# Hybrid decoder step: h rejoined on VectorE among the first attention units, late query rotation behind the first maxima, mLSTM stores waited for one stage later

## Chip, core and metric

The program runs on one core of a Trainium2 chip. The metric is the device time of one execution in microseconds (us). The core has five engines with their own instruction streams: TensorE (PE in the rows; PEld is its weight load), VectorE (DVE), ScalarE (ACT), GpSimd (POOL) and SyncE (SP), which here issues nearly all DMA transfers. They wait for one another through semaphores.

## What is computed

The reference is one decoder layer for two groups of requests: a prompt of 512 positions and 8 sequences that decode 4 positions each, 544 rows in all. What bears on the change:

```python
h = rmsnorm(x, g_pre_mix) * (1.0 + sc_m) + sh_m
mq, mk, mv, mo, mi, mf, aq, akv, ag, ga, gb = split_in_proj(h @ w_in + b_in)
hm, new_m = mlstm(mq, mk, mv, mi, mf, mo, m_norm_w, *mstate)
q = rope(aq.reshape(B, T, A_HEADS, A_HEAD_DIM), pos)
...
mixed = jax.nn.sigmoid(ga) * (hm @ w_branch_m) + jax.nn.sigmoid(gb) * (ha @ w_branch_a)
```

`mlstm` is a matrix memory of 4 heads of 256x256; it returns the new states C and n, for the prompt and for each of the 8 sequences, as outputs. `ha` is sparse attention with 16 query heads in 4 groups, over compressed, selected and window keys. For the prompt of 512 positions the selected and the window branch both see all earlier keys. `h` is needed again, for the gates `ga` and `gb`, after the attention.

## The kernel before

The program is a sequence of stages, each a block in which every engine has its own code. At the end of a block all engines meet: the next stage's first instruction runs on no engine before the last engine is through with its code of this one, waits included. The stages around the change, in order:

- the prompt's mLSTM (`block_mlstm_prompt`). One head after the other; VectorE copies each head's state to `cout` and `nout`, SyncE stores them (`p_C`, `p_n`, semaphore `cst`), and its last instruction waits until all have landed.
- the decode mLSTM (`block_mlstm_decode`). A loop over the 8 sequences b. TensorE turns the old state, forms the state's increment, and does a piece of the output gate's product between (`gate_product`, ten units u of 512 columns by a row tile; unit 4 is the tile of the 32 decode rows). VectorE forms the new state (`c_new`, line 1329) and moves the gate product out of its bank (`evacuate`, line 1287; four partial sums for the 32 rows, line 271), which frees the bank for the next unit. In the first two steps it also takes the head statistics. SyncE loads the state two steps on and stores each new one; at its end it stores `s_n` and waits for all stores.
- the output stage of the mLSTM (`block_mlstm_out`), in which SyncE has no code.
- the attention's input stage (`block_attention_in`). There h is split into two rounded parts, `hat_rounded` and `ht_rounded`, and the second overwrites h. The last query columns stay behind as `q_late`, without their rotation.
- the prompt attention (`block_attention_prompt`). 36 units n: in each of four groups of heads one compressed unit and then, for each of four query tiles, a unit of the selected and one of the window branch. So unit 0 is compressed, units 1 and 2 have 128 keys, 3 and 4 256, 5 and 6 384, 7 and 8 512, and unit 9 is compressed again. In a unit TensorE makes the scores (`score`), VectorE the maxima (`largest`), ScalarE the exponentials, VectorE the weights and the scaling (`weights`, `scale`, of the unit before); TensorE turns the scaled weights two units later and multiplies them with the values three units later. The scores of a unit wait for the exponentials of the one before. Ahead of this VectorE rotates the late queries (`rotate`, lines 1417 to 1422, once for the four prompt tiles and once for the 32 decode rows), and TensorE turns them in five pieces, one beside each unit from the second. GpSimd puts h together again from its two parts (line 2131).

The order on each engine is the order in which the code is written; nothing is scheduled by a planner.

Of the kernel before, what the change touches and what calls it, by code (L numbers as in the profile page):

```python
# [22 lines left out]
ALU = mybir.AluOpType  # L23
# [3 lines left out]
P = 128  # L27
# [829 lines left out]
def block_mlstm_prompt(nc, s):  # L857

    a = s.args
    with ExitStack() as ctx:  # L860
# [7 lines left out]
        cout = sb("c_out", [P, 2, MD])  # L868
        nout = sb("n_out", [1, MD])
# [3 lines left out]
            "p_act_step", "p_pt_ready", "p_ktm_ready", "p_o_free", "p_c_stored", "p_c_copied")]  # L873
        block = ctx.enter_context(nc.Block())
# [3 lines left out]
        def _(sp):  # L878
# [6 lines left out]
            sp.wait_ge(cst, 32 * MH)  # L885
# [159 lines left out]
def block_mlstm_decode(nc, s):  # L1045
# [7 lines left out]
    with ExitStack() as ctx:  # L1053
# [35 lines left out]
        cload, cstore = [cin0, cin1], [st0, st1]  # L1089
        block = ctx.enter_context(nc.Block())  # L1090
# [8 lines left out]
        def _(sp):  # L1099
# [6 lines left out]
            sp.dma_start(norm_w, a["m_norm_w"][0].partition_broadcast(P)).then_inc(rows_in, 16)  # L1106
            for b in range(NB):
# [9 lines left out]
            sp.wait_ge(ncol, 2)  # L1117
            sp.dma_start(a["s_n"][0].rearrange("b h k -> (b h) k"), nout[:]).then_inc(nst, 16)
            sp.wait_ge(nst, 16)
            for p in range(2):  # L1120
                sp.wait_ge(cstore[p], 16 * (NB // 2))
# [118 lines left out]
        def _(dve):  # L1240
# [79 lines left out]
            for b in range(NB):  # L1320
# [7 lines left out]
                for h in range(MH):  # L1328
                    dve.scalar_tensor_tensor(cout[:, p, h], cin[p][:, h], s.decay[:, h, b:b + 1],
                                             s.ps[:, S_BANK(h), :].rearrange("p (v n) -> p v n", v=2),  # L1330
                                             ALU.mult, ALU.add).then_inc(cnew, 1)
                if b == 0:
# [10 lines left out]
                if EARLY + b < 2 * TILES:  # L1343
# [14 lines left out]
def block_mlstm_out(nc, s):  # L1358

    with ExitStack() as ctx:
# [6 lines left out]
        block = ctx.enter_context(nc.Block())  # L1368

# [689 lines left out]
def block_attention_prompt(nc, s):  # L2059
# [4 lines left out]
    with ExitStack() as ctx:  # L2064
# [18 lines left out]
        restored = sem("h_restored")  # L2083
# [43 lines left out]

        @block.gpsimd
        def _(pool):
            for n in range(KT):  # L2130
                pool.tensor_tensor(s.ht[:, n, 0:SEQ], s.hat_rounded[:, n, 0:SEQ], s.ht_rounded[:, n, 0:SEQ], ALU.add).then_inc(restored, 1)

        @block.tensor
        def _(pe):
# [71 lines left out]
            for n in range(N + WEIGH):  # L2206
                if n < N:
                    score(n)
                if 1 <= n <= R + 1:
                    turn_late_queries(n - 1)  # L2210
# [6 lines left out]
        def _(act):  # L2217
# [47 lines left out]
            for n in range(N + TURN):  # L2265
                if n < N:
                    exponent(n)
                if 1 <= n <= R + 1:
                    move_late_queries(n - 1)
# [4 lines left out]
        def _(dve):  # L2274
            link = Chain(dve, step)

            tmp = prob[:, HELD - 1, 0:2].rearrange("p a n -> p (a n)").rearrange("p (k t h d) -> p k t h d", k=4, t=PT_, h=2 * G)
            q = s.q_late[:].rearrange("p t (h d) -> p t h d", d=AD)
# [1193 lines left out]
```

## Time and profile before

| | |
|---|---|
| three runs | 1917.64, 1915.08 and 1918.59 us; median 1917.64 |
| the profiled execution | 1916.11 us |
| its span | 1914.4 us, of which 1.7 us of the time above lie outside |
| TensorE's mean granted clock | 0.947 of full speed |

The span is the time from the first to the last instruction that the profiler recorded. The times in the rows are microseconds from its start.
### The profile page before, as it was taken

What the parts mean: (1) busy time and instruction counts of PE and PEld (TensorE: products, weight loads), DVE (VectorE), ACT (ScalarE), POOL (GpSimd) and SP (SyncE); (2) the same over time, 40 slices, a digit from 0 to 9 for tenths busy, and PEclk for the clock granted to TensorE, in tenths of its full rate; (3) what the DMA queues carried; (4) which work ended last, traced back from release to release, by engine and by line L of the source; (5) the groups of instructions that cost most, each with busy time, mean ns of one, the idle gap of its engine ahead of it and who ended that gap; (6) DMA issues with size and microseconds to landing.
All of it is one profiled execution on the core that took longest, in us unless ns stands there. A gap on an engine that the chain in (4) does not pass through costs nothing. (4 is left out here: it accounts for less than half of the span.)

```text
span 1914.4 us, 35889 instructions
## 1 busy us (share of the span) xinstructions
PE 1744.3 (91%) x13471; PEld 1382.6 (72%) x13471; DVE 908.6 (47%) x1955; ACT 707.8 (37%) x1311; POOL 115.2 (6%) x258
## 2 busy tenths in 40 slices
PE   5999998896997988889999997999996999998998
PEld 2787455454776555568888885999974999997776
DVE  2320344557335777625555553522255444455454
ACT  2322021143211666624444444422142455555342
POOL 0000000000002000011222100000000111110000
PEclk8899999998998999989999997899997999998999
DMA  8554111373611320065666654222141233332122
GB/s 315 180 188 178 44 51 59 116 241 104 179 69 41 141 88 1 1 199 183 218 216 218 221 160 132 89 89 89 45 149 45 67 88 88 88 88 97 61 102 74
DMA packets 190513, 229.65 MB, mean 120 GB/s; under 512 B 22743, under 2 KB 143516, under 8 KB 190115
## 3 DMA queue, kind: packets, MB, share of 16 engines
q1 hardware_dynamic: 181454, 198.92, 32.0%
q0 software_dynamic: 8960, 29.37, 4.7%
q8 instruction: 68, 1.11, 0.2%
q14 instruction: 31, 0.25, 0.0%
HBM read 212.72 MB, written 23.85 MB: 124 GB/s over the span
## 5 line engine op out<-in xcount | busy, mean ns | idle before, releaser
L227 PE MATMUL ps<-h_high,up_split_weights 128*128 128x272 f32 x1408 | 235.9, 290 | 6.5 <-DVE h_low L215 6.5
L227 PEld LDWEIGHTS ps<-h_high,up_split_weights 128*128 128x128 f32 x1408 | 199.8, 190 | 6.6 <-issue 6.6
L227 PE MATMUL ps<-h_low,up_split_weights 128*128 128x272 f32 x704 | 146.0, 289 | 0.0
L1963 PE MATMUL ps<-dc_segments_fm,cmp_w_sb 64*128 64x128 f32 x2048 | 139.5, 280 | 0.3 <-DVE dc_segments_fm L2002 0.3
L1963 PEld LDWEIGHTS ps<-dc_segments_fm,cmp_w_sb 64*128 64x128 f32 x2048 | 122.5, 187 | 18.6 <-issue 18.6
L2975 PE MATMUL ps<-ffn_out_split_weights,ffn_out_split_lhs 128*128 128x512 f32 x528 | 127.9, 401 | 1.5 <-DVE ffn_out_split_lhs L3042 1.5
L2975 PEld LDWEIGHTS ps<-ffn_out_split_weights,ffn_out_split_lhs 128*128 128x128 f32 x528 | 99.9, 191 | 35.3 <-issue 9.2
L227 PEld LDWEIGHTS ps<-h_low,up_split_weights 128*128 128x128 f32 x704 | 111.6, 190 | 0.0
L227 PE MATMUL ps<-h_high,branches_split_weights 128*128 128x272 f32 x512 | 89.7, 296 | 7.1 <-DVE h_low L215 7.1
L2056 POOL DMA_DIRECT2D weights<-in_cache_cmp_kv x112 | 60.2, 538 | 433.3 <-issue 433.3
L1947 PE MATMUL ps<-ident_sb,weights 128*128 128x128 f32 x512 | 82.7, 298 | 2.8 <-ACTq L2576 2.5
L170 DVE TENSOR_TENSOR up_split_weights<-weights,up_split_weights 128x2048 fp32r<-128x2048 f32 x22 | 50.4, 2292 | 72.7 <-ACT up_split_weights L163 72.7
L227 PEld LDWEIGHTS ps<-h_high,branches_split_weights 128*128 128x128 f32 x512 | 75.5, 196 | 7.3 <-DVE branches_split_weights L2856 7.2
L2230 ACT ACTIVATE prob<-ps,minus_max 128x128 f32<-128x128 f32 (+3 forms) x128 | 65.9, 526 | 39.1 <-DVE minus_max L2289 39.1
L163 ACT CAST up_split_weights<-weights 128x2048 fp32r<-128x2048 f32 x22 | 41.9, 1903 | 94.7 <-DMA weights<-in_w_up 79.1
L2289 DVE TENSOR_REDUCE minus_max<-ps 128x1 f32<-128x128 f32 (+3 forms) x128 | 54.2, 483 | 43.9 <-PE ps L2166 43.7
L2856 DVE TENSOR_TENSOR branches_split_weights<-weights,branches_split_weights 128x2048 fp32r<-128x2048 f32 x16 | 36.7, 2292 | 75.9 <-ACT branches_split_weights L2827 75.9
L2584 ACT COPY k_turned<-ps 128x512 f32<-128x512 f32 x80 | 44.7, 588 | 75.1 <-PE ps L2467 75.1
L1947 PEld LDWEIGHTS ps<-ident_sb,weights 128*128 128x128 f32 x512 | 62.4, 152 | 12.6 <-issue 4.9
L1138 PE MATMUL ps<-weights,h_fm 128*128 128x512 f32 x128 | 62.4, 637 | 8.7 <-PEq L860 3.7
L2180 PE MATMUL ps<-ident_sb,prob 128*128 128x128 f32 (+1 forms) x384 | 57.6, 288 | 11.5 <-ACT prob_turned L2255 10.2
L2002 DVE COPY dc_segments_fm<-ps 128x512 f32<-128x512 f32 x64 | 44.0, 687 | 50.7 <-PE ps L1947 48.9
(543 smaller groups left out, 3476.8 us busy)
## 6 DMA issues: line engine op xcount, KB each, us to landing
slc_pages<-in_cache_slc_kv SPq DMA_DIRECT2D x256, 128.0 KB, 2.3
weights<-in_cache_cmp_kv POOLq DMA_DIRECT2D x112, 256.0 KB, 3.8
weights<-in_w_in SPq DMA_DIRECT2D x13, 2048.0 KB, 8.6
weights<-in_w_up SPq DMA_DIRECT2D x44, 512.0 KB, 4.5
ada_rest_weights<-in_w_ada SPq DMA_DIRECT2D x16, 1024.0 KB, 7.7
mlstm_fm_then_residual<-in_state_C SPq DMA_DIRECT2D x8, 1024.0 KB, 6.2
out_s_C<-c_new SPq DMA_DIRECT2D x8, 1024.0 KB, 9.1
win_rows<-in_cache_win_kv SPq DMA_DIRECT2D x16, 512.0 KB, 4.3
```

Of the source, the lines that this page charges most:

```text
L170: dve.tensor_tensor(self.rounded[:, s, 1, :], raw, self.rounded[:, s, 0, :], ALU.subtract).then_inc(self.ready, 1)
L227: last = pe.matmul(out(half), a[:, k, c0:c0 + P], b[:, k, half * HALF:(half + 1) * HALF], start=k == 0 and n == 0, stop=k == KT - 1 and n ...
L1138: last = pe.matmul(s.ps[0:rows(t), O_BANK(u), :], s.ht[:, k, cols(t)], ring.view(c)[:, k, :], start=k == 0, stop=k == KT - 1)
L1947: last = pe.transpose(self.bank(v)[:, P * pg:P * (pg + 1)], source(first + pg)[:, 256 * kv + P * gp:256 * kv + P * (gp + 1)], self.s.ident[:])
L1963: last = pe.matmul(out[:, :, self.wide * h:self.wide * (h + 1)], s.w1[AD * o:AD * (o + 1), kv, at].rearrange("p a e -> p (a e)"), self.xt[ ...
L2002: copy(self.xt[:, u % 2, :, gp, at:at + per], self.bank(v).rearrange("p (s n) -> p n s", n=STRIDE)).then_inc(done, 1)
L2056: eng.dma_start(pages[:, pg, :], cache[0, bass.ds(page, 1)].rearrange("o n x g d -> (o n) (x g d)")).then_inc(loaded, 16)
L2180: last = pe.transpose(s.ps[0:width, T_BANK(q), P * at:P * (at + 1)], held(n, piece)[:, width * j:width * (j + 1)], s.ident[:])
L2230: act.activation(held(n, piece), s.ps[:, S_BANK(piece), 0:keys(n)], ACT.Exp, bias=nmax[:, n % 2, piece, 0:1], accum_out=sums[:, n % HELD, ...
L2289: dve.tensor_reduce(nmax[:, n % 2, piece, 0:1], bank[:, 0:keys(n)], X, ALU.max, negate=True).then_inc(maxed, 1)
L2584: act.copy(kT[:, (v // 2) % 2, v % 2, :], s.ps[:, 6 + v % 2, :]).then_inc(k_moved, 1)
L2975: last = pe.matmul(s.ps[0:rows(t), t, :], x[:, k, cols(t)], w[:, k, :], start=k0 + k == 0 and term == 0, stop=k0 + k == ktiles - 1 and ter ...
```

## The change

Four edits, all in the order of instructions or in the place of a wait.

1. SyncE no longer waits for the prompt states' stores at the end of their stage; it does so in the next stage, after that stage's first loads. The buffers `c_out` and `n_out` are kept so long.
2. In the decode mLSTM the store of `s_n` is issued ahead of the loop over the sequences, and the waits for all stores go to SyncE in the output stage.
3. In the second step of the decode loop VectorE moves out gate unit 4 ahead of the head statistics.
4. In the prompt attention h is put together by VectorE, one of eight tiles in each of the units 0 to 7, and the late queries are rotated (the same twelve instructions, now in a function `rotate_late_queries`) behind the scaling of unit 0; their five pieces are turned one unit later.

```diff
@@ block_mlstm_prompt @@
                 sp.dma_start(a["p_n"][0, 0, h:h + 1, :], nout[:]).then_inc(cst, 16)
-            sp.wait_ge(cst, 32 * MH)
...
@@ block_mlstm_decode @@
             sp.dma_start(norm_w, a["m_norm_w"][0].partition_broadcast(P)).then_inc(rows_in, 16)
+            sp.wait_ge(s.heads_stored, 32 * MH)
+            sp.wait_ge(ncol, 2)
+            sp.dma_start(a["s_n"][0].rearrange("b h k -> (b h) k"), nout[:]).then_inc(nst, 16)
             for b in range(NB):
...
-            sp.wait_ge(ncol, 2)
-            sp.dma_start(a["s_n"][0].rearrange("b h k -> (b h) k"), nout[:]).then_inc(nst, 16)
-            sp.wait_ge(nst, 16)
-            for p in range(2):
-                sp.wait_ge(cstore[p], 16 * (NB // 2))
...
@@ block_mlstm_decode @@
+                if EARLY + b == PT_:
+                    evacuate(EARLY + b)
                 if b == 0:
                     link(statistics((0, 1)))
...
-                if EARLY + b < 2 * TILES:
+                if EARLY + b < 2 * TILES and EARLY + b != PT_:
                     evacuate(EARLY + b)
...
@@ block_mlstm_out @@
+        @block.sync
+        def _(sp):
+            n_stored, even_stored, odd_stored = s.states_stored
+            sp.wait_ge(*n_stored)
+            sp.wait_ge(*even_stored)
+            sp.wait_ge(*odd_stored)
...
@@ block_attention_prompt @@
-        @block.gpsimd
-        def _(pool):
-            for n in range(KT):
-                pool.tensor_tensor(s.ht[:, n, 0:SEQ], s.hat_rounded[:, n, 0:SEQ], s.ht_rounded[:, n, 0:SEQ], ALU.add).then_inc(restored, 1)
...
-                if 1 <= n <= R + 1:
-                    turn_late_queries(n - 1)
+                if 2 <= n <= R + 2:
+                    turn_late_queries(n - 2)
...
-                if 1 <= n <= R + 1:
-                    move_late_queries(n - 1)
+                if 2 <= n <= R + 2:
+                    move_late_queries(n - 2)
...
+            def restore(k):
+
+                dve.tensor_tensor(s.ht[:, k, 0:SEQ], s.hat_rounded[:, k, 0:SEQ], s.ht_rounded[:, k, 0:SEQ], ALU.add)
...
-                dve.wait_ge(restored, KT)
                 dve.wait_ge(weighed, whole_before(n + 1))
...
                 if 1 <= n < N + 1:
                     weights(n - 1)
                     scale(n - 1)
+                if n == 1:
+                    rotate_late_queries()
+                if n < KT:
+                    restore(n)
```

VectorE's order at the start of the prompt attention before: the end of the rotation (lines 1421 and 1417 to 1422) and the first two of the first maxima's groups (2294 to 2296).

```order
L1422 TENSOR_TENSOR weights<-prob 128x32x8
L1417 TENSOR_TENSOR prob<-weights,mlstm_fm_then_residual 32x64
L1418 TENSOR_TENSOR prob<-weights,mlstm_fm_then_residual 32x64
L1419 TENSOR_TENSOR prob<-weights,mlstm_fm_then_residual 32x64
L1420 TENSOR_TENSOR prob<-weights,mlstm_fm_then_residual 32x64
L1421 TENSOR_TENSOR weights<-prob 32x8x8
L1422 TENSOR_TENSOR weights<-prob 32x8x8
L2294 TENSOR_REDUCE minus_max<-ps 128x4
L2295 TENSOR_SCALAR minus_max<-minus_max 128x4
L2296 TENSOR_TENSOR prob<-ps,minus_max 128x124
```

And after the change: the last of the four groups of first maxima (2301 to 2303), the first sum of h (2288), the maxima of unit 1 (2296), weights and scaling of unit 0 (2314 to 2329), and then the rotation (1424 and on; the lines are numbered anew).

```order
L2301 TENSOR_REDUCE minus_max<-ps 128x4
L2302 TENSOR_SCALAR minus_max<-minus_max 128x4
L2303 TENSOR_TENSOR prob<-ps,minus_max 128x124
L2288 TENSOR_TENSOR h_fm<-attention_fm_rounded,h_fm_rounded 128x512
L2296 TENSOR_REDUCE minus_max<-ps 128x1 x4
L2314 TENSOR_REDUCE sums<-prob 128x16
L2320 TENSOR_SCALAR alpha<-sums 128x16
L2321 RECIPROCAL alpha<-alpha 128x16
L2322 TENSOR_TENSOR alpha<-alpha,branch_gates 128x16
L2329 TENSOR_TENSOR prob<-prob,alpha 128x124 x4
L1424 TENSOR_TENSOR prob<-weights,mlstm_fm_then_residual 128x256
L1425 TENSOR_TENSOR prob<-weights,mlstm_fm_then_residual 128x256
```

The rotation has moved behind the first scaling, and a sum of h stands between the maxima of units 0 and 1.

VectorE's order in the second step of the decode loop before: the new state, the head statistics (`head_stats`, `head_mean_var`), and the moving out of the gate product.

```order
L1329 SCALAR_TENSOR_TENSOR c_new<-mlstm_fm_then_residual,decay,ps 128x512 x4
L1295 BN_STATS head_stats<-qk_fm 128x6 x8
L1299 BN_AGGR head_mean_var<-head_stats 128x2 x8
L1287 TENSOR_TENSOR output_gates<-ps,v_and_ones 32x512
L271 TENSOR_TENSOR output_gates<-ps,output_gates 32x512 x3
L1273 TENSOR_SCALAR v_of_sequence<-v_of_heads,w_of_sequence 128x256
L1274 TENSOR_TENSOR q_of_sequence<-qk_fm,dec_row 128x256
```

After the change, in the same place:

```order
L1327 SCALAR_TENSOR_TENSOR c_new<-mlstm_fm_then_residual,decay,ps 128x512 x4
L1285 TENSOR_TENSOR output_gates<-ps,v_and_ones 32x512
L271 TENSOR_TENSOR output_gates<-ps,output_gates 32x512 x3
L1293 BN_STATS head_stats<-qk_fm 128x6 x8
L1297 BN_AGGR head_mean_var<-head_stats 128x2 x8
L1271 TENSOR_SCALAR v_of_sequence<-v_of_heads,w_of_sequence 128x256
L1272 TENSOR_TENSOR q_of_sequence<-qk_fm,dec_row 128x256
```

The two groups for the gate product stand ahead of the two groups of statistics.

SyncE's end of the decode mLSTM before, with its waits: the last state stores, a weight load, the store of n, and the end of the stage.

```order
L1113 DMA out_s_C<-c_new 128x8x256
L1113 DMA out_s_C<-c_new 128x8x256 [waits d_c_new] x2
L124 DMA weights<-in_w_in 128x8x512 [waits d_o_done]
L1118 DMA out_s_n<-n_out_rows 32x256 [waits d_n_col]
L1053 UNCONDITIONAL_BRANCH [waits d_stored1,d_stored0,d_n_stored]
L1478 UNCONDITIONAL_BRANCH [waits barrier_Pool_Activation_PE_DVE_SP_release]
```

After the change, from the last state stores to the end of the output stage:

```order
L1116 DMA out_s_C<-c_new 128x8x256
L1116 DMA out_s_C<-c_new 128x8x256 [waits d_c_new] x2
L124 DMA weights<-in_w_in 128x8x512 [waits d_o_done]
L1052 UNCONDITIONAL_BRANCH
L1370 UNCONDITIONAL_BRANCH [waits barrier_Pool_Activation_PE_DVE_SP_release]
L1361 UNCONDITIONAL_BRANCH [waits d_stored1,d_stored0,d_n_stored]
L1485 UNCONDITIONAL_BRANCH [waits barrier_Pool_Activation_PE_DVE_SP_release]
```

The store of n is gone from here (it stands right behind the stage's first loads, with a wait for `d_n_col` and `p_c_stored`), the stage ends without a wait for a store, and the waits for the three store semaphores stand in the next stage.

## Rows read from the trace of the kernel before

**Rows 1.** The page's first part: busy time, share of the span and instructions of each engine.

```profile
PE 1744.3 (91%) x13471; PEld 1382.6 (72%) x13471; DVE 908.6 (47%) x1955; ACT 707.8 (37%) x1311; POOL 115.2 (6%) x258
```

**Rows 2.** SyncE's waits, 250 to 460 us: total us, times, longest.

```profile
SPq L1111 <- PE ps L1152: 77.3, 6, 29.1
...
SPq L860 <- DMA out_p_n<-n_out: 1.4, 1, 1.4
...
SPq L1121 <- DMA out_s_C<-c_new: 2.8, 1, 2.8
...
SPq L1053 <- DMA out_s_n<-n_out_rows: 6.3, 1, 6.3
```

**Rows 3.** Timeline, prompt mLSTM's end: start, us, what, [idle before, releaser].

```profile
323.81 0.33 SPq L884 DMA_DIRECT2D out_p_n<-n_out  x1
...
326.02 8.80 PE L1138 MATMUL ps<-weights,h_fm 128*128 128x512 f32 x16 [3.71 <-PEq L860]
```

**Rows 4.** Timeline, end of the decode mLSTM and start of the output stage.

```profile
441.89 1.21 DVE L1305 TENSOR_TENSOR output_gates<-output_gates,v_and_ones 32x1024 f32<-32x1024 f32 x1
...
447.29 5.06 PE L1402 MATMUL ps<-ident_sb,output_gates 128*128 128x128 f32 x32 [14.72 <-PEq L1053]
```

**Rows 5.** Timeline, first steps of the decode loop.

```profile
346.10 7.11 PE L1138 MATMUL ps<-weights,h_fm 128*128 128x512 f32 x16 [1.82 <-DVE output_gates L1287]
...
368.87 1.06 PE L263 MATMUL ps<-weights,h_fm 128*32 128x512 f32 x8
...
369.70 2.70 DVE L1295 BATCH_NORM_STATS2 head_stats<-qk_fm 128x6 f32<-128x256 f32 x8
...
373.11 0.68 DVE L1287 TENSOR_TENSOR output_gates<-ps,v_and_ones 32x512 f32<-32x512 f32 x1
...
373.83 2.13 DVE L271 TENSOR_TENSOR output_gates<-ps,output_gates 32x512 f32<-32x512 f32 x3
...
376.10 6.53 PE L1138 MATMUL ps<-weights,h_fm 128*128 128x512 f32 x8 [3.20 <-DVE output_gates L271]
...
389.98 3.70 PE L1138 MATMUL ps<-weights,h_fm 128*128 128x512 f32 x8
```

**Rows 6.** Busy time of each engine by stretches, granted clock, DMA.

```profile
376.10:383.00 6.90, 6.90 (x13) 3.17 (x14) 3.25 (x7) 0.00 (x0) 0.00 (x0) 0.58 0.30 108
...
640.00:660.00 20.00, 17.89 (x126) 9.92 (x124) 16.27 (x46) 15.50 (x44) 0.00 (x0) 1.00 0.60 211
```

**Rows 7.** Timeline, start of the prompt attention.

```profile
607.54 10.93 POOL L2131 TENSOR_TENSOR h_fm<-attention_fm_rounded,h_fm_rounded 128x512 f32<-128x512 f32 x8 [606.94 <-POOLq L1437]
...
607.78 1.97 PE L2166 MATMUL ps<-kc_prompt,qT_prompt 64*128 64x31 f32 x32
...
609.24 1.48 DVE L1419 TENSOR_TENSOR prob<-weights,mlstm_fm_then_residual 128x256 f32<-128x256 f32 x1
...
619.00 0.27 DVE L2294 TENSOR_REDUCE minus_max<-ps 128x4 f32<-128x124 f32 x1
...
622.00 0.61 PE L2158 MATMUL ps<-causal_add,identity_bf 128*128 128x128 bf16 x4 [12.25 <-DVE prob L2296]
...
625.61 0.88 DVE L2322 TENSOR_TENSOR prob<-prob,alpha 128x124 f32<-128x124 f32 x4
...
626.95 0.37 ACT L2230 ACTIVATE prob<-ps,minus_max 128x128 f32<-128x128 f32 x1 [1.26 <-DVE minus_max L2289]
```

**Rows 8.** Instructions by line: ns min/median/max, first and last start.

```profile
L1417 DVE TENSOR_TENSOR attention_bias<-q_tm,mlstm_fm_then_residual x2: 214/316/419, 581.1 to 583.3; 128x256 f32<-128x256 f32 x1, 32x64 f32<-32x64 f32 x1
...
L1422 DVE TENSOR_TENSOR q_tm<-attention_bias x2: 206/312/418, 582.9 to 584.1; 128x256 f32<-128x256 f32 x1, 32x64 f32<-32x64 f32 x1
...
L1801 DVE TENSOR_TENSOR h_fm_rounded<-h_fm,attention_fm_rounded x8: 680/682/685, 457.5 to 465.7; 128x512 fp32r<-128x512 f32 x8
```

**Rows 9.** Timeline, the maxima of units 4 and 7.

```profile
635.82 1.42 DVE L2289 TENSOR_REDUCE minus_max<-ps 128x1 f32<-128x256 f32 x4 [0.75 <-PE ps L2166]
...
648.54 2.48 DVE L2289 TENSOR_REDUCE minus_max<-ps 128x1 f32<-128x512 f32 x4 [0.67 <-PE ps L2166]
```

More of the change, by code:

```diff
@@ L867, in block_mlstm_prompt @@
         vw = sb("v_weighted", [P, PT_, MD])
-        cout = sb("c_out", [P, 2, MD])
-        nout = sb("n_out", [1, MD])
+        cout, nout = s.c_out, s.n_out
         den = sb("den", [P, 2])
@@ L873, in block_mlstm_prompt @@
             "p_act_step", "p_pt_ready", "p_ktm_ready", "p_o_free", "p_c_stored", "p_c_copied")]
+        s.heads_stored = cst
         block = ctx.enter_context(nc.Block())
@@ L1089, in block_mlstm_decode @@
         cload, cstore = [cin0, cin1], [st0, st1]
+        s.states_stored = [(nst, 16), (st0, 16 * (NB // 2)), (st1, 16 * (NB // 2))]
         block = ctx.enter_context(nc.Block())
@@ L2082, in block_attention_prompt @@
             "moved", "weighed", "step", "copied")]
-        restored = sem("h_restored")
         block = ctx.enter_context(nc.Block())
@@ L2275, in _, with rotate_late_queries @@
             link = Chain(dve, step)
-            tmp = prob[:, HELD - 1, 0:2].rearrange("p a n -> p (a n)").rearrange("p (k t h d) -> p k t h d", k=4, t=PT_, h=2 * G)
-            q = s.q_late[:].rearrange("p t (h d) -> p t h d", d=AD)
-            link(rotate(dve, link, s.rope, tmp, q[:, 0:PT_, :, 0:ROPE], q[:, 0:PT_, :, ROPE:2 * ROPE], P, range(PT_), 2 * G))
-            rotate(dve, link, s.rope, tmp, q[0:DEC, PT_:TILES, :, 0:ROPE], q[0:DEC, PT_:TILES, :, ROPE:2 * ROPE], DEC, [PT_], 2 * G) \
-                .then_inc(q_ready, 1)
+            def rotate_late_queries():
+                tmp = prob[:, HELD - 1, 0:2].rearrange("p a n -> p (a n)").rearrange("p (k t h d) -> p k t h d", k=4, t=PT_, h=2 * G)
+                q = s.q_late[:].rearrange("p t (h d) -> p t h d", d=AD)
+                link(rotate(dve, link, s.rope, tmp, q[:, 0:PT_, :, 0:ROPE], q[:, 0:PT_, :, ROPE:2 * ROPE], P, range(PT_), 2 * G))
+                rotate(dve, link, s.rope, tmp, q[0:DEC, PT_:TILES, :, 0:ROPE], q[0:DEC, PT_:TILES, :, ROPE:2 * ROPE], DEC, [PT_], 2 * G) \
+                    .then_inc(q_ready, 1)
+            def restore(k):
+                dve.tensor_tensor(s.ht[:, k, 0:SEQ], s.hat_rounded[:, k, 0:SEQ], s.ht_rounded[:, k, 0:SEQ], ALU.add)
             def largest(n):
@@ L3357, in program @@
                 s.hdec = mb("h_dec", [DEC, MH, MD])
+                s.c_out = mb("c_out", [P, 2, MD])
+                s.n_out = mb("n_out", [1, MD])
                 block_mlstm_in(nc, s)
```

## The prediction

> **What bounds the kernel now.** The page says that TensorE is busy for 91% of the span [rows 1], so time can only come from stretches in which it stands still or runs at its lower clock. I went through TensorE's timeline for idle stretches over a microsecond, then asked the waits and the timeline at the four of them that lie where the diff has edits. The waits of SyncE between 250 and 460 us show three that end on a store: 1.4 us at the end of the prompt mLSTM, and 2.8 and then 6.3 us at the end of the decode mLSTM [rows 2]. All engines pass the end of a stage together, so each of these can hold everybody. The timelines there show it: TensorE stands for 3.71 us ahead of 326.02 [rows 3] and for 14.72 us ahead of 447.29, with VectorE done at 441.89 + 1.21 = 443.10 [rows 4]. In the second step of the decode loop TensorE stands for 3.20 us behind VectorE [rows 5], and at the start of the prompt attention for 12.25 us behind the last of the first maxima [rows 7].
>
> **A: end of the prompt mLSTM.** Removed is SyncE's wait for the last store. SyncE is through with issuing it at 323.81 + 0.33 = 324.14, waits 1.4 us, and TensorE begins at 326.02 [rows 2, 3], so the passage from the last engine's end to the next stage's first work takes 326.02 - 324.14 - 1.4 = 0.48. Without the wait work begins at about 324.6: 1.4 us. The wait for the store now stands ahead of the decode loop on SyncE, long after the store has landed; behind it are the store of n and the loop's transfers, of which more under C. Then there is the clock. After the 3.71 us of standing, the sixteen passes of the first gate product took 8.80 us; after a stand of 1.82 us the same sixteen took 7.11 [rows 3, 5]. So the stand costs up to 1.7 us more. The new stand is 3.71 - 1.4 = 2.3 us, between 1.82, after which the pace was the full one, and 3.20, after which the granted clock was 0.58 and eight passes took 6.53 [rows 5, 6]. Bounds 0 and 1.7; with the new stand between the two I take half, 0.9. A is 2.3, between 1.4 and 3.1.
>
> **B: the second decode step.** VectorE now moves the 32-row sum out (0.68 + 2.13 us, from 373.11 to 375.96) ahead of the head statistics, which began at 369.70. The product that it moves is finished at 368.87 + 1.06 = 369.93, so it starts there and takes the same 2.85: the bank is free at 372.8 and not at 375.96 [rows 5]. TensorE has its other work until about 372.9 (376.10 less the 3.20 of idle time), so the stand of 3.2 us shrinks to nothing: 3.1. The product that follows then finds the clock still up: its eight passes take 3.70, as in the next step at 389.98, and not 6.53, which is 2.8 more [rows 5, 6]. The statistics are now late by 2.9 us, but all that reads them comes several steps later. Behind them VectorE's next state update comes at the time it had, while TensorE needs it only after a whole product more. B is 5.9; if the clock falls all the same it is 3.1.
>
> **C: end of the decode mLSTM.** The small store of n went out behind a 2 MB weight load, and SyncE waited 6.3 us for it, until 447.29 - 0.48 = 446.8 [rows 2, 4]. It is now issued ahead of the loop, where SyncE's longest wait of the stage, 29.1 us, covers its issue [rows 2]; the first transfer of the loop, next on SyncE, is not late. The stage then ends with VectorE at 443.10, and the next begins 0.48 later: 447.29 - 443.58 = 3.7. The waits for the state stores move to SyncE in the output stage, where SyncE has nothing else. SyncE's wait for them, 2.8 us, was over where the 6.3 began, at 446.8 - 6.3 = 440.5, before that stage even starts [rows 2, 4]; covered. If the last of them came later, the output stage still lasts over 6 us and would hide it.
>
> **D: start of the prompt attention.** Today VectorE rotates the late queries first, beside GpSimd's eight sums: an instruction over 128x256 takes 1.48 us there [rows 7], the same instruction in the stage before took 0.42, and the whole rotation of 12 instructions ran there from 581.1 to 584.1 + 0.2 = 584.3, 3.2 us [rows 8]. So the first maxima start at 619.00, though the scores were there at 607.78 + 1.97 = 609.75 at the latest.
> After the change the maxima start at about 609.0 to 609.75 (the first of four groups is scored half way) and take 622.00 - 619.00 = 3.0 as now. TensorE scores unit 1 at about 612.2, not 622.00. VectorE puts the first tile of h together (0.68, [rows 8]) while it would wait for that. From the start of unit 1's scores to the end of scaling unit 0 it takes 625.61 + 0.88 - 622.00 = 4.5, until 616.7. Then come the rotation, 3.2, and the second sum, 0.68, until 620.6. Now the maxima of unit 2 start; ScalarE's first exponential of that unit follows 0.3 us behind, at about 620.9, where it now starts at 626.95 [rows 7]: 6.0 gained. Six sums are left, one in each of the units 2 to 7, 0.68 each. VectorE idles 0.75 to 0.67 us for the scores of units 4 to 7 [rows 9], where the sums of units 3 to 6 come to stand, so these just fit; if none fits, the six cost 6 x 0.68 = 4.1. The rotated queries are turned one unit later than now; each turn has the same size, except that the small last one falls beside a longer unit. I count 0.2 for both. D is 5.8, with 1.9 if nothing fits and 7 if the first maxima start at 609.0 and TensorE is at its full clock.
>
> A rule weighed here. The Trainium skill ("Perfetto Trace Analysis", section Optimizing Scalar/DVE Operations) says that moving work between GpSimd and VectorE might not help, because they share an SBUF port. By it the two orders would do the same work one after the other, and D would be what is left when VectorE's share is counted in full. In rows that is: VectorE worked ahead of the maxima for 619.00 - 607.5 = 11.5 (it began with GpSimd, [rows 7]) and would now be late by a rotation and eight sums, 3.2 + 8 x 0.68 = 8.6, so D would be 2.9. The trace bears out the first half of it (1.48 against 0.42) and not the second, because VectorE's stands in these units are filled.
>
> **The sum.** 2.3 + 5.9 + 3.7 + 5.8 = 17.7 us against the profiled execution's 1916.11: 1898.4. The median of the three runs shown is 1.5 above the profiled execution, which makes 1899.9; I say 1899. A change within 0.2% (3.8 us) is about what cannot be told from none. Nothing in the diff touches what comes after the prompt attention, and each later stage starts when the one before it ends, so the gain should come through whole.
>
> **Rivals.**
> *The sums and the rotation are exposed (chance 0.16).* D is 1.9 to 2.9, the total 14.3, the time 1902. For it: the cover ahead of units 4 to 7 exceeds a sum by 0.07 us at most, or falls short of it by 0.01. Against: the scaled weights go out ahead of the sum, so that only the next maxima can be late.
> *The clock falls all the same (0.12).* A is 1.4 and B 3.1, the total 14.0, the time 1902. For it: 2.3 us of standing is left in A. Against: in B no stand is left.
> *A wait for a load takes C's place (0.06).* The attention's input stage starts 3.7 us nearer to the weight load that SyncE issued last in the decode stage. If it had to wait for it, C would be gone: 14.0 left, 1902. For it: the n store had to wait behind that load. Against: the stage begins with weights that were loaded much earlier.
> *The clock stays down in the prompt attention (0.04), slower than before.* One long stand becomes two short ones, at about 610 to 612 and 616 to 620, and behind them short products with VectorE and ScalarE between them. At the lower level each microsecond of TensorE's work costs another. TensorE works 17.89 of 20 us between 640 and 660 [rows 6]; the gain of 17.7 is used up if the clock stays down for 17.7 / 0.89 = 20 us longer than now, and if it stays down for 25 us longer the time is 1920. Against: the mean clock of that stretch is 1.00 today, with the same waits in it. The Trainium skill ("TensorE: Matmul & The Clock Gate", section A second HAM failure mode: psum-queue depth-cycling) has this rule: many small stands between groups of products make the clock swing between its levels. That the trace's 1.00 is from just such a stretch speaks against it here.
>
> **Range and chances.** The forecast with its bounds (A 1.4 to 3.1, D 4 to 7) has 0.62 and reaches from 1896 to 1902; the three middle rivals lie at 1902, two of them together at 1905. Later stages have stands of their own, after which the clock may fall earlier or later when all shifts by 18 us; for that I add some microseconds on both sides: 1893.5 to 1905.5. Faster by over 0.2%: 0.93; within it 0.04; slower 0.03.
>
> **What would show it.** TensorE's stand at the start of the decode mLSTM falls from 3.71 to about 2.3, that of 3.20 in its second step is gone and the product behind it takes 3.7; the stand ahead of the output stage falls from 14.72 to about 11; in the prompt attention the stand of 12.25 falls to about 2.3, with a second one of 3 to 4 us behind unit 2's scores, and unit 8 starts about 6 us earlier against the stage's start. GpSimd has no sums. The prediction is wrong if the sums make every unit up to the seventh longer, if SyncE's waits come back under another name, or if the granted clock after 612 stays at 1.2 GHz for over 20 us.

## The result

The changed kernel took 1900.82 us (median of five runs, 1896.07 to 1904.77) against 1917.64 of the kernel before (five runs, the three shown earlier and two more): a ratio of 0.9915, 95% interval 0.9899 to 0.9932. Run again later (below) it took 1897.19, ratio 0.9900 [0.9885, 0.9914]. The prediction was 1899, with a range of 1893.5 to 1905.5.

The profiled execution of after took 1904.77 us, 11.3 less than that of before, although the four places of the change gain 17.6 us in the same trace. (A stand is a stretch in which TensorE has no work; a pass is one of its products over 512 columns.) So there are two things to read: whether each place gained what was forecast, and where some 6 us went.

The page's first part and SyncE's waits between 250 and 460 us, of after:

```profile
PE 1750.1 (92%) x13471; PEld 1389.6 (73%) x13471; DVE 904.9 (48%) x1963; ACT 707.9 (37%) x1311; POOL 104.5 (5%) x250
```

```profile
SPq L1108 <- DVE n_out_rows L1278: 14.1, 1, 14.1
...
SPq L1361 <- PEq L1361: 7.4, 1, 7.4
SPq L1052 <- PEq L1052: 6.8, 1, 6.8
```

TensorE's busy time has *grown* from 1744.3 to 1750.1 [rows 1] with the same number of products: it waits less, and works longer at its lower clock (mean granted clock 0.944, before 0.947). SyncE has no wait for a store left (compare [rows 2]); at the ends of the decode mLSTM (L1052) and of the output stage (L1361) it now waits for the other engines. L1108 is the new wait ahead of the loop, of 14.1 us, and what is queued behind it came in time: the loop's later steps take 44.04 us as before (table below).

The timeline of after at the four places, and at the output stage:

```profile
324.42 0.33 SPq L884 DMA_DIRECT2D out_p_n<-n_out  x1
...
325.27 8.80 PE L1136 MATMUL ps<-weights,h_fm 128*128 128x512 f32 x16 [2.34 <-PEq L860]
...
369.25 0.68 DVE L1285 TENSOR_TENSOR output_gates<-ps,v_and_ones 32x512 f32<-32x512 f32 x1 [0.22 <-PE ps L263]
...
369.97 2.13 DVE L271 TENSOR_TENSOR output_gates<-ps,output_gates 32x512 f32<-32x512 f32 x3
...
372.02 2.69 DVE L1293 BATCH_NORM_STATS2 head_stats<-qk_fm 128x6 f32<-128x256 f32 x8
...
372.24 3.67 PE L1136 MATMUL ps<-weights,h_fm 128*128 128x512 f32 x8
...
435.15 1.21 DVE L1303 TENSOR_TENSOR output_gates<-output_gates,v_and_ones 32x1024 f32<-32x1024 f32 x1
...
436.67 6.40 PE L1409 MATMUL ps<-ident_sb,output_gates 128*128 128x128 f32 x32 [10.83 <-PEq L1052]
...
445.36 3.41 PE L263 MATMUL ps<-weights,h_fm 128*32 128x512 f32 x16 [1.69 <-PEq L3309]
...
600.80 0.29 DVE L2301 TENSOR_REDUCE minus_max<-ps 128x4 f32<-128x124 f32 x1 [2.22 <-PE ps L2167]
...
603.68 0.68 DVE L2288 TENSOR_TENSOR h_fm<-attention_fm_rounded,h_fm_rounded 128x512 f32<-128x512 f32 x1
...
603.82 0.61 PE L2159 MATMUL ps<-causal_add,identity_bf 128*128 128x128 bf16 x4 [2.16 <-DVE prob L2303]
...
608.23 0.42 DVE L1424 TENSOR_TENSOR prob<-weights,mlstm_fm_then_residual 128x256 f32<-128x256 f32 x1
...
611.41 0.67 DVE L2288 TENSOR_TENSOR h_fm<-attention_fm_rounded,h_fm_rounded 128x512 f32<-128x512 f32 x1
...
611.54 1.12 PE L2145 MATMUL ps<-ident_sb,weights 128*128 128x128 f32 x4 [2.70 <-DVE weights L1429]
...
612.32 0.37 ACT L2231 ACTIVATE prob<-ps,minus_max 128x128 f32<-128x128 f32 x1 [5.30 <-DVE minus_max L2296]
```

Read them against [rows 3, 4, 5 and 7]: the stands of 3.71, 3.20, 14.72 and 12.25 us are now 2.34, none, 10.83 and 2.16 with a second one of 2.70. Behind the stand of 2.34 the sixteen products still take 8.80. Behind that of 10.83 they take 6.40, where it was 5.06 [rows 4].

Stage lengths follow, each from the first TensorE instruction of one stage in the timeline to that of the next; "before" and "after" were profiled twice (the second time as an experiment, below).

| stage, us | before | before again | after | after again |
|---|---|---|---|---|
| start to the prompt mLSTM | 256.37 | 257.73 | 258.56 | 252.34 |
| prompt mLSTM | 69.65 | 69.70 | 66.71 | 67.02 |
| decode mLSTM to its third step | 60.85 | 60.86 | 54.88 | 53.19 |
| third step to the last | 44.05 | 44.04 | 44.04 | 44.04 |
| last step to the output stage | 16.37 | 16.36 | 12.48 | 12.47 |
| output stage, and on to the first products of split parts | 11.02 | 11.02 | 13.58 | 13.59 |
| prompt attention, first nine units | 52.34 | 52.38 | 46.01 | 45.96 |
| its other units | 190.14 | 189.08 | 189.38 | 189.39 |
| decode attention | 349.16 | 349.81 | 353.04 | 354.03 |

The attention's split products (149.1 us) and all later stages differ by less than 0.7 us each. The profiled pair adds up: 17.6 of the four places, less 2.6 in the output stage and on, 3.9 in the decode attention and 2.2 ahead of the prompt mLSTM (which varies by more between the two profiles of after), plus 1.6 in the prompt mLSTM beside its stand and 0.8 in the other units, makes 11.3. So what was given back lies in stages in which the change alters nothing that TensorE, VectorE or ScalarE does; in the output stage it adds waits on SyncE, which end before the other engines do (L1361 above). The granted clock goes with it; after, the output stage and on, and the decode attention (behind the length stand the busy times of PE, PEld, DVE, ACT and POOL; PEclk is the third number from the end):

```profile
436.67:450.25 13.58, 10.41 (x56) 7.48 (x57) 6.11 (x18) 10.96 (x20) 0.00 (x0) 0.67 0.44 153
...
834.77:1187.81 353.04, 328.22 (x4081) 272.85 (x4081) 173.97 (x525) 157.21 (x283) 52.72 (x99) 0.90 0.60 189
```

The same two stretches of before:

```profile
447.29:458.31 11.02, 7.67 (x57) 5.93 (x57) 6.11 (x18) 8.99 (x18) 0.00 (x0) 0.87 0.23 57
849.95:1199.11 349.16, 322.50 (x4080) 268.02 (x4081) 173.82 (x525) 157.08 (x283) 52.61 (x99) 0.93 0.60 191
```

VectorE's and ScalarE's work in the decode attention is the same to 0.2 us; TensorE's has grown by 5.7 at 0.90 in place of 0.93.

### The profile page after: what moved, and what is told of

Its sections match the earlier page's. It is cut to its first block and busy times, and to the rows that moved or that the text cites. A ratio compares the mean times of both kernels' runs of the same rounds, so it can differ in the third digit from the quotient of the medians.

```text
span 1903.1 us, 35879 instructions
## 1 busy us (share of the span) xinstructions
PE 1750.1 (92%) x13471; PEld 1389.6 (73%) x13471; DVE 904.9 (48%) x1963; ACT 707.9 (37%) x1311; POOL 104.5 (5%) x250
## 5 line engine op out<-in xcount | busy, mean ns | idle before, releaser
L227 PEld LDWEIGHTS ps<-h_high,branches_split_weights 128*128 128x128 f32 x512 | 75.5, 196 | 7.3 <-DVE branches_split_weights L2866 7.2
L2181 PE MATMUL ps<-ident_sb,prob 128*128 128x128 f32 (+1 forms) x384 | 58.0, 289 | 11.3 <-ACT prob_turned L2256 9.6
L1550 PE MATMUL ps<-qT_prompt_rounded,attention_fm_rounded 128*128 128x512 f32 x160 | 65.3, 408 | 1.5 <-DVE h_fm_rounded L1808 1.5
```

Source lines behind the costliest of these rows:

```text
L227: last = pe.matmul(out(half), a[:, k, c0:c0 + P], b[:, k, half * HALF:(half + 1) * HALF], start=k == 0 and n == 0, stop=k == KT - 1 and n ...
L1550: last = pe.matmul(s.ps[:, t, :], x[:, kt, cols(t)], w, start=kt == 0 and term == 0, stop=kt == KT - 1 and term == 2)
L2181: last = pe.transpose(s.ps[0:width, T_BANK(q), P * at:P * (at + 1)], held(n, piece)[:, width * j:width * (j + 1)], s.ident[:])
```

## The experiments

The theory at the start: each edit gains what its own place shows, by the prediction's steps; in D the gain comes from taking eight sums from GpSimd, beside which VectorE is slow. The rivals: D's gain comes from the order (maxima ahead of the rotation) and not from GpSimd; the gain is not a sum of four, since the clock takes part of it back elsewhere.

### Without edit 4, and edit 4 alone

The first is the kernel after with the prompt attention of before; the second is before with the prompt attention of after (all that the diff shows under `block_attention_prompt`).

> The change without its fourth edit: the prompt attention starts as before, with the rotation first and h put together on GpSimd. If each edit gives its own gain and they add up, the first nine units take 52.3 us again (46.0 in the changed kernel), TensorE stands for about 12.3 us behind unit 0, and the time is about 6.3 us above the changed kernel's: 1907. If the first three edits give nothing that lasts (their gain is taken back by the clock or by a later wait), it is about as slow as before, 1915 or more.

> The kernel before with the fourth edit alone. If the edits add up, the first nine units take 46.0 us and the time falls by about 6.3 us to about 1911; the three stands in the mLSTM stages are as before (3.7, 3.2 and 14.7 us). If the gain at the start of the attention only came with the shift of the stages ahead of it, the nine units take over 50 us and the time stays within 2 us of 1917.

Measured: 1907.2 us, ratio 0.9949 [0.9936, 0.9963], without it; 1910.18, 0.9969 [0.9956, 0.9981], with it alone. The nine units take 52.62 and 47.15 us, and the stages of the mLSTM are in the second as in before. The two halves, 0.0051 and 0.0031, make 0.0082 of the 0.0085 measured for all four edits. D is worth about 6 us by itself. The 47.15 us are 1.15 more than expected: TensorE's work in the nine units takes 39.02 us there at a granted clock of 0.78, and 36.24 at 0.85 in after.

### What in edit 4 gains

GpSimd's sums back at the start, rotation late:

```diff
+        @block.gpsimd
+        def _(pool):
+            for n in range(KT):
+                pool.tensor_tensor(s.ht[:, n, 0:SEQ], s.hat_rounded[:, n, 0:SEQ], s.ht_rounded[:, n, 0:SEQ], ALU.add).then_inc(restored, 1)
...
-                if n < KT:
-                    restore(n)
```

> The changed kernel, but GpSimd puts h together, all eight tiles at the start of the attention, while VectorE takes the first maxima first and rotates late. Theory of order (the gain is that the first maxima no longer stand behind the rotation): TensorE restarts about 2.2 us behind unit 0's scores, as in the changed kernel, and the nine units take 46 us or up to 1 us less, since VectorE has no sums. Theory of contention (the gain is that VectorE and GpSimd no longer hold each other up): the rotation falls beside the last third of GpSimd's sums, takes 5 to 8 us in place of 3.2 and the scaling of unit 0 up to 4 us more, and the nine units take 48 to 52 us.

And the rotation ahead of the maxima, the sums on VectorE tile by tile (the pieces of the late queries turned from unit 1 again):

```diff
+            rotate_late_queries()
             for n in range(N + WEIGH + 1):
...
-                if n == 1:
-                    rotate_late_queries()
```

> The changed kernel, but with the rotation ahead of the first maxima as before; VectorE still puts h together tile by tile. Theory of order: most of the gain goes, the nine units take 49 to 52 us. Theory of contention: the rotation takes 3.2 us where it took 11.5, the first maxima start at about 3.3 us after the stage's start and TensorE restarts at about 6.3 us (4.4 in the changed kernel, 14.5 before), but there is no second stand behind unit 2's scores, so that the nine units take 44 to 46 us, up to 2 us less than in the changed kernel.

Measured: 1899.63 us, ratio 0.9922 [0.9905, 0.9939], nine units 48.51, with the sums on GpSimd; 1895.14, 0.9891 [0.9876, 0.9907], nine units 43.56, with the rotation first. The timeline of the first (sums on GpSimd, rotation late):

```profile
596.79 8.58 POOL L2138 TENSOR_TENSOR h_fm<-attention_fm_rounded,h_fm_rounded 128x512 f32<-128x512 f32 x7
...
597.24 0.83 DVE L2308 TENSOR_SCALAR minus_max<-minus_max 128x4 f32<-128x4 f32 x1
...
602.11 0.61 PE L2165 MATMUL ps<-causal_add,identity_bf 128*128 128x128 bf16 x4 [4.33 <-DVE prob L2309]
...
606.75 0.42 DVE L1424 TENSOR_TENSOR prob<-weights,mlstm_fm_then_residual 128x256 f32<-128x256 f32 x1
```

Beside GpSimd the bound on the maxima, an instruction over 128x4, takes 0.83 and then three times 0.67 us, where after has 0.17; the four groups take 5.1 us in place of 3.0, and TensorE stands for 4.33 in place of 2.16. The rotation begins when GpSimd is through (596.79 + 8.58 = 605.37) and is at its full pace, 0.42. So the time of the theory of contention came true (48 to 52 us), but not its step: the maxima were slowed and not the rotation. GpSimd's sums cost time in both orders, at the rotation in before and at the maxima here. The Trainium skill says of this ("SBUF — State Buffer", section SBUF: two separate sides) that the pair of ports which the two share is an exclusive lock for a whole instruction, not a split bandwidth; the waits, each shorter than a sum (8.58 / 7 = 1.23), agree with it. Which ports the slowed instruction takes, no run here shows.

The timeline with the rotation first:

```profile
597.12 0.43 DVE L1424 TENSOR_TENSOR prob<-weights,mlstm_fm_then_residual 128x256 f32<-128x256 f32 x1 [0.80 <-PEq L1444]
...
600.31 0.27 DVE L2301 TENSOR_REDUCE minus_max<-ps 128x4 f32<-128x124 f32 x1
...
603.32 0.61 PE L2159 MATMUL ps<-causal_add,identity_bf 128*128 128x128 bf16 x4 [3.92 <-DVE prob L2303]
...
606.58 0.61 PE L2159 MATMUL ps<-causal_add,identity_bf 128*128 128x128 bf16 x4 [0.45 <-ACT prob L2231]
```

Without GpSimd the whole rotation takes 600.31 - 597.12 = 3.2 us, most of it while VectorE would wait for the first scores anyway (2.22 us in after), and the second stand is gone (0.45 in place of 2.70). The nine units are even below the 44 to 46 us of the theory of contention. So the theory of order fell as the reason for after's gain. The order does count as long as GpSimd's sums stay where they were: there the late rotation gains 52.34 - 48.51 = 3.8 us, since the maxima lose 5.1 - 3.0 = 2.1 us to the sums and the rotation lost 619.00 - 607.5 - 3.2 = 8.3 [rows 7]. Without the sums it costs 46.01 - 43.56 = 2.45.

### Rotation first, and the sums spread

```diff
+            SUMS = {0: 0, 7: 2, 10: 1, 11: 3, 16: 4, 19: 6, 20: 5, 25: 7}
...
-                if n < KT:
-                    restore(n)
+                if n in SUMS:
+                    restore(SUMS[n])
```

> As the run with the rotation first, but only the first sum of h stays in unit 0; the other seven stand in units 7, 10, 11, 16, 19, 20 and 25, where VectorE idles. If the sums of the units 1 to 7 are covered, as the prediction took them to be, the first nine units take 43.6 us as in the run with the rotation first, and the time is the same, 1895. If they are exposed behind the maxima (VectorE shows almost no idle time in units 4 to 7 of that run), up to six times 0.68 us come off: the nine units take down to 39.5 us, and the time is between 1891 and 1894.

Measured: 1895.58 us, ratio 0.9886 [0.9869, 0.9903]; the nine units take 43.69. Taking six sums out of the first units changes nothing there: they were covered, as the prediction said. This and the run with the rotation first can't be told apart; both beat before by 1.1%.

### Without edit 3

The kernel after, with gate unit 4 moved out behind the statistics again; run twice.

```diff
-                if EARLY + b == PT_:
-                    evacuate(EARLY + b)
...
-                if EARLY + b < 2 * TILES and EARLY + b != PT_:
+                if EARLY + b < 2 * TILES:
```

> The kernel after, without edit 3 alone (gate unit 4 is moved out behind the head statistics again). By the prediction's own step B (stand and clock both) the stand of 3.20 us in the second decode step comes back, the eight passes behind it take 6.5 us in place of 3.67, the part of the decode loop from its first product to the third step goes from 54.9 to 60.8 us, and the time is that of the kernel after plus 6: about 1907. By the rival (only the stand counts, and the clock falls somewhere else anyway) that part grows by 3.1 us and the time is about 1904.

> The kernel after without edit 3, once more, one profile. If a stand of 3.20 us in the second step lowers the clock only behind the longer stand at the start of the stage, the eight passes behind it take 3.7 us again. If it is chance from execution to execution, they may take 6.5 us.

Measured: 1900.33 us, ratio 0.9927 [0.9906, 0.9948], and in the one execution measured again 1904.72. The time alone does not settle it (1897.43 to 1908.15). The traces do. TensorE in the first profile:

```profile
323.28 7.10 PE L1136 MATMUL ps<-weights,h_fm 128*128 128x512 f32 x16 [2.34 <-PEq L860]
...
371.66 3.67 PE L1136 MATMUL ps<-weights,h_fm 128*128 128x512 f32 x8 [3.20 <-DVE output_gates L271]
```

and in the second, of the very same kernel:

```profile
325.21 8.80 PE L1136 MATMUL ps<-weights,h_fm 128*128 128x512 f32 x16 [2.34 <-PEq L860]
...
375.29 6.39 PE L1136 MATMUL ps<-weights,h_fm 128*128 128x512 f32 x8 [3.20 <-DVE output_gates L271]
```

The stand of 3.20 us comes back in both, and edit 3 is what takes it away. The first profile fits the rival: the part to the third step takes 56.29 us, 3.1 more than in after's second profile, taken beside it (53.19, below). The medians differ by 3.1 too (1900.33 against 1897.19), but their intervals overlap (0.9906 to 0.9948 and 0.9885 to 0.9914). The second fits step B: 60.71 us, 5.83 more than the 54.88 of after's first profile, which had the same 8.80 at its start. So neither holds of every execution, and the theory of the second expectation, that the longer stand at the start is to blame, fell: that stand is 2.34 in both. The two profiles are from two chips, so the chip is not excluded as a reason; the six executions of the first, all on one chip, spread over 10 us by themselves.

### After and before again

> The kernel after, unchanged. In its first profile the output stage took 8.69 us (7.59 in before), the passage to the split 4.89 (3.43) and the decode attention 353.0 (349.2), with lower granted clocks. If the clock of these stages differs from execution to execution by chance, at least one of the three is back within 0.5 us of before, or the decode attention is off 353.0 by over 1 us, and the median is 1897 to 1903. If the change itself lowers the clock there, all three repeat within 0.5 us, and what the four edits gained is given back by some 7 us in every execution.

> The kernel before, unchanged, one profile. If lengths of stages that the change does not touch differ by chance, the decode attention is off its 349.2 us by over 1 us, at a granted clock that differs from 0.93, and the stages with the edits repeat (69.65, 60.85 and 52.34 us). If they are fixed for a kernel, the decode attention repeats within 0.5 us.

Measured: 1897.19 us (1895.69 to 1900.08), ratio 0.9900 [0.9885, 0.9914]; and 1917.14 in the one execution of before. TensorE in after's second profile:

```profile
319.36 7.11 PE L1136 MATMUL ps<-weights,h_fm 128*128 128x512 f32 x16 [2.34 <-PEq L860]
...
429.06 6.37 PE L1409 MATMUL ps<-ident_sb,output_gates 128*128 128x128 f32 x32 [10.83 <-PEq L1052]
```

The start runs at the full pace this time (8.80 in the first profile), the output stage is slow again, and the decode attention, at 354.03, differs by 0.99 from the first: at the bound that I had set, so not decided for that stage. The output stage repeats to 0.01 us. Before's decode attention, 349.81 in its second profile, is 0.65 off the first, between the two bounds that I had set: not decided either. Its stages with the edits repeat to 0.05 us.

### Edits 1, 2 and 3, each alone on the kernel before

Their diffs are those of the section on the change, one edit at a time.

> The kernel before with edit 1 alone (the wait for the prompt states' stores moved into the next stage). Both theories expect the stand at the start of the decode mLSTM at 2.3 us in place of 3.7. If it is the longer stand there that also brings the fall of the clock in the second step (the run without edit 3 had a stand of 3.20 us there and no fall), the first sixteen passes take 7.1 us, the eight behind the stand of 3.20 take 3.7, the part to the third step 56.3 us in place of 60.85, and the time is about 1911. If a stand of 3.20 us lowers the clock by itself, the eight passes take 6.5, the part 59 to 61 us, and the time is 1914 to 1916.

> The kernel before with edit 3 alone (gate unit 4 moved out ahead of the statistics). By the prediction's step B the part from the decode mLSTM's first product to the third step falls by 5.9 us, from 60.85 to 54.9, with the stand of 3.7 us and 8.80 us for sixteen passes ahead of it as before, and the time is about 1911. If the fall of the clock only moves to another place of the same part, that part falls by 3.1 us to 57.7, and the time is about 1914.

> The kernel before with edit 2 alone (the store of n ahead of the loop, the waits for the states' stores in the output stage). Both theories expect the passage from the last step to the output stage at 12.5 us in place of 16.4. If the shorter stand leaves the clock as it was, the output stage stays at 7.6 us and the passage behind it at 3.4, and the time is 3.9 us under before: about 1913. If the shorter stand brings the later fall of the clock that the kernel after showed in its profiles (8.7 and 4.9 us), 2.5 us of it are given back at once, and the time is about 1915.5.

| edit alone | median us | ratio | start of the decode mLSTM: stand, 16 products | second step: stand, 8 products | output stage and on |
|---|---|---|---|---|---|
| 1 | 1915.51 | 1.0007 [0.9993, 1.0021] | 2.35, 7.11 | 3.20, 3.67 | 13.59 |
| 3 | 1913.42 | 0.9988 [0.9974, 1.0001] | 3.71, 8.58 | none, 3.67 | 13.59 |
| 2 | 1913.16 | 0.9985 [0.9975, 0.9995] | 3.71, 8.61 | 3.20, 6.68 | 11.18 |

Each edit moves its own stand as forecast. Edit 1 alone took the fall in the second step away with it, as its first theory said (56.29 us for the part to the third step), and yet its time is that of before, where the other theory had it: in its profile 4.56 + 1.35 us are gained up to the third step, and 2.57 are lost in the output stage and on, another 1.56 in the attention's split products behind it. Edit 3 alone gains 0.0012 x 1916 = 2.3 us in place of the 5.9 expected, with an interval that includes none: the part to the third step takes 56.36 us, between the two theories (the third product of sixteen passes took 8.80 there), 4.5 are gained and 2.57 lost in the output stage and on. Edit 2 alone gains 3.89 in its place, and its output stage and passage stay at 11.18 us, as its first theory said; its time, 0.9985, fits both theories within the interval.

The profiles of all fourteen executions put side by side show a pattern in the output stage, which nothing here tests. It and the passage behind it take 11.0 to 11.2 us in the five in which the clock had fallen in the second step (6.39 to 6.68 for eight products); of the nine in which it had not, seven have 13.6. The two others (without edit 4; rotation first with the sums spread) take 11.2 and have had 8.80 us for the third product of sixteen passes; so has edit 3 alone, with 13.6.

## Why the prediction was right, step by step

**A, 2.3 us.** The wait was worth what was said: 3.71 - 2.34 = 1.37 against 1.4. The clock term, 0.9 as half of 1.7, was none in the profiled execution (8.80 behind the stand of 2.34), where the prediction's rival had it. Over the nine profiles with this stand the sixteen products took 7.1 in seven; in two of those the third product of sixteen passes paid the 1.7 instead. That leaves 5 of 9 without a loss, or 0.9 on the mean; the five profiles with 3.71 have all paid. The half was right as a mean by luck: it was put midway between two rows, and the runs show all or nothing from one execution to the next. One of the two rows does not hold either. The stand of 1.82 us, after which the pace was "the full one", stands ahead of that third product in all fourteen profiles, and in four of them the product took 8.80.

**B, 5.9 us.** 60.85 - 54.88 = 5.97: VectorE moved the sum out from 369.25 to 372.10, the stand is gone, and the eight products take 3.67 [rows 5]. The statistics, now behind, delayed nobody. But of the 5.9, 2.8 was clock, and this part need not stay. In five of the seven profiles with edit 3 the output stage and the passage behind it are 2.56 us longer. The step that failed is "the gain should come through whole". It failed some 60 us on, in the mLSTM's own output stage and in the attention's input, which the prediction had not named; in the profiled pair another 3.9 us went in the decode attention, one of the later stages for which I had widened the range.

**C, 3.7 us.** 16.37 - 12.48 = 3.89; the stage ends with VectorE at 435.15 + 1.21 = 436.36 and the next begins 0.31 later (0.48 assumed). The weight load did not take the place of C: the split products behind the passage take 149.1 us as before.

**D, 5.8 us.** 52.34 - 46.01 = 6.33 at unit 9. Counted from the stage's first product (599.38 in after, 607.47 in before), the first exponentials of unit 2 come 6.54 us earlier, with 6.0 forecast; the second stand is 2.70, with 3 to 4 forecast. The reason given holds too: sums beside VectorE's work were the cost, and the spread sums show that beside the later units they are covered. By the rule of the Trainium skill that I weighed ("Perfetto Trace Analysis", section Optimizing Scalar/DVE Operations: a move between the two engines might not help) D would have been 2.9; the trace shows 6.33, with the rotation no longer slowed and the sums where VectorE would stand. What I took over unexamined from the change was the late rotation, which costs 2.45.

**The sum.** The four places gained 1.4 + 6.0 + 3.9 + 6.3 = 17.6 in the profiled execution, against 17.7, and 6.3 of it, net, went in other stages. Put together by the means over profiles, 1.4 + 0.9 + 3.1 + 2.8 + 3.9 + 6.3 = 18.4 less 2.56 x 5/7 = 1.8 makes 16.6. The mean of the ten runs of after, 1899.25, is 16.8 under the mean of the 58 runs of before that stand beside the experiments, 1916.05. This was worked out afterwards, and the decode attention isn't in it, so it proves nothing. The prediction took nothing off for losses behind the four places. In the profiled pair these made the gain 11.3; that the median comes within 2 us of 1899 all the same is in part luck.

**Open.** What decides in an execution whether a stand of 2.34 or 3.20 us is followed by the lower clock is not shown: the same kernel does both. One thing goes with it. In the first 6 us of the prompt mLSTM, over 60 us ahead of the stand of 2.34, the granted clock was 0.76 or 0.77 in the two profiles with 8.80 behind that stand, 0.52 in the two in which the third product paid, and 0.50 in four of the five that paid nothing (0.72 in the fifth). With that clock the stage ahead is some 1.5 us shorter (66.7 against 68.2 to 68.3 us), so that stage and product together take 75.3 to 75.5 in eight of the nine: that is the 1.6 us which the prompt mLSTM gained beside its stand. Why the two go together is open. Nor is it settled whether the change itself lengthens the decode attention: it took 353.0 and 354.0 in two profiles of after and 349.2 and 349.8 in two of before, but 346.9 to 353.5 in the four variants that keep edits 1 to 3 and alter only the first attention units, and 347.3 and 352.6 in the two profiles of one kernel, the one without edit 3. So it varies for one kernel by more than that difference. The four edits alone come to 0.0007 - 0.0012 - 0.0015 - 0.0031 = -0.0051, less than the 0.0085 to 0.0100 of all together; with such intervals that is a hint and no proof that they help one another.

## What to carry to other kernels

Price a stand in two parts, and keep them apart: the time the engine waits, which each edit here gained in every profile of it as far as it was forecast (1.4, 3.1 and 3.9 us; 5.2 to 7.0 for the nine units, with 5.8 forecast), and the clock behind it, whose gain may be lost again at the next stand. So a gain at one place is not yet a gain of the program: edits 1 and 3 alone cannot be told from none in time. A wait for a store at the end of a stage in which all engines meet holds them all; moving it cost nothing here, where the buffer could be kept. When work moves from GpSimd to VectorE, put it where VectorE would stand, and leave work that is already covered, like the rotation under the first scores, where it is.

## What the runs showed of the hardware

Most of the spread of a kernel's time here goes with the clock: over these 58 runs of before from 1908.89 us, at a mean granted clock of 0.953, to 1922.39 at 0.941. A straight line with an offset for each kernel through all runs has 0.87 us for each 0.001; by it, an estimate, 2.7 of the 16.8 us above go with a higher mean clock (0.9485 against 0.9454). Part of that clock may be the change's own, where a stand that is gone had slow products behind it.

I had not expected that a stand of the same length has no fixed price: 2.34 us was followed by 7.1 us for sixteen products seven times and by 8.80 twice, 3.20 us by 3.67 for eight products twice and by 6.39 to 6.68 five times. In the two with 3.67 every product since the stage's start had been at the full clock; in the five others one had not.

And how long an instruction is says little of what it loses to GpSimd. In before the rotation's instructions over 128x256 went from 0.42 to 1.48 us beside the sums, and three of those over 32x64 from 0.21 to 1.16 and 1.29: both lose about 1 us, with sums of 10.93 / 8 = 1.37 each [rows 7]. The bound over 128x4, from and to SBUF, went from 0.17 to 0.67 or 0.83 us, while the maxima and additions around it, which read PSUM, kept their 0.28 and 0.29.
